# Row-by-diagonal products in 64x64 quarters of the array, with crossed sums in PSUM banks of their own

### What is the reference?

```python
def peer_layer(h, w_q, subkeys, u_tab, v_tab):
    q = (h @ w_q).reshape(bsz, seq_len, PEER_HEADS, 2, PEER_HALF)
    s = jnp.einsum('blhpd,hpkd->blhpk', q, subkeys).astype(jnp.float32)
    s_top, i_top = lax.top_k(s, PEER_TOPK)
    ...
    idx = i1 * PEER_N_KEYS + i2
    gate = jax.nn.softmax(score, axis=-1)
    ...
    def expert_block(args):
        hb, ib, gb = args
        u = u_tab[ib]
        act = jax.nn.gelu(jnp.einsum('td,ted->te', hb, u))
        return jnp.einsum('te,ted->td', gb * act, v_tab[ib])
```

### What does the change do?

The 128x128 diagonal product becomes products of 64x64 quarters. `fold` is two 64x64 identities, one above the other, and a row's diagonal is stored as 128x64. A "straight" row uses the quarters (0,0) and (1,1) of the array and sums in `py`; a "crossed" row uses the quarters (0,1) and (1,0) and sums in `pz`, with the two halves of the tokens exchanged. Batches take their rows in pairs, one straight and one crossed; only batches 0 to 10 of the third tile have all rows straight. At a tile's end ScalarE copies `pz` out and TensorE adds it to `py` with its halves exchanged back (`swap`). PSUM is one tensor of eight banks, laid out anew: the later projection units (u >= 6) use one bank per half instead of two alternating pairs, the branch products of a step share one bank and are released together, and query and score products use banks 0 and 1. VectorE sums no rows, and the loops over batches are unrolled.

```diff
-BY_DVE = {b: 4 if b < EARLY + 4 else 3 for b in range(EARLY, EARLY + 4 + 8)}
+CROSSED_FROM = {TILES - 2: 11}
...
-        diag = sb("diag", [P, RING, P])
-
-        pf = ctx.enter_context(nc.psum_tensor("pf", [P, 4, 512], F32))
-        px = ctx.enter_context(nc.psum_tensor("px", [P, D], F32))
-        py = ctx.enter_context(nc.psum_tensor("py", [P, D], F32))
+        diag = sb("diag", [P, RING, 64])
+        fold = sb("fold", [P, 64])
+
+        ps = ctx.enter_context(nc.psum_tensor("ps", [P, 8, 512], F32))
+        po = ps[:, 2, :]
+        px = ps[:, 2:4, :].rearrange("p b n -> p (b n)")
+        pz = ps[:, 4:6, :].rearrange("p b n -> p (b n)")
+        py = ps[:, 6:8, :].rearrange("p b n -> p (b n)")
...
+        def crossed(j, b):
+
+            return b >= CROSSED_FROM.get(j, 0)
...
+        def late_bank(g, half):
+
+            return ps[:, 4, :] if g == 0 and half == 1 else ps[:, 3, :]
...
-            return pf[:, 2 + e, :] if f < 2 else pf[:, 2 * e:2 * e + 2, :].rearrange("p b n -> p (b n)")
+            return ps[:, e, :] if f < TILES - 1 else ps[:, 3 * e:3 * e + 2, :].rearrange("p b n -> p (b n)")
```

ScalarE:

```diff
-                for s in range(BATCH - by_dve(n)):
-                    activation(diag[:, BATCH * u + s, :], ident[:], ACT.Copy,
+                for s in range(BATCH):
+                    activation(diag[:, BATCH * u + s, :], fold[:], ACT.Copy,
                                scale=coef[:, u, s:s + 1]).then_inc(diag_ready, 1)
...
                 eng.wait_ge(v_done, SEL * (j + 1))
-                link(activation(h2[:, j % 2, :], py[:], ACT.Square, accum_out=ss2[:, 1:2]))
+                copy(spare, pz).then_inc(swap_ready, 1)
+                eng.wait_ge(swapped, j + 1)
+                link(activation(h2[:, j % 2, :], py, ACT.Square, accum_out=ss2[:, 1:2]))
```

VectorE:

```diff
-                for k in range(2):
-                    eng.wait_ge(br_mm, 2 * n - 1 + k)
-                    s = sg[:, 2 * P * k:2 * P * (k + 1)]
-                    link(dve.tensor_tensor(s, s, pf[:, 1 + k, 0:2 * P], ALU.mult))
-                    dve.tensor_tensor(mixT[:, k, :], s[:, 0:P], s[:, P:2 * P], ALU.add).then_inc(mix_ready, 1)
+                eng.wait_ge(br_mm, n)
+                link(dve.tensor_tensor(sg[:], sg[:], ps[:, 1, :], ALU.mult))
+                s = sg[:].rearrange("p (k g n) -> p k g n", k=2, g=2)
+                dve.tensor_tensor(mixT[:], s[:, :, 0, :], s[:, :, 1, :], ALU.add).then_inc(mix_ready, 1)
...
-                for i in range(by_dve(n)):
-                    s, k = BATCH - by_dve(n) + i, by_dve_before(n) + i
...
-                        dve.scalar_tensor_tensor(out=acc, in0=row, scalar=coef[:, u, s:s + 1], in1=acc,
-                                                 op0=ALU.mult, op1=ALU.add).then_inc(acc_done, 1)
...
+            dve.tensor_tensor(fold[:], ident[:, 0:64], ident[:, 64:128], ALU.add).then_inc(s_fold, 1)
```

TensorE:

```diff
+            def late_half(g, u, half):
+
+                n = width(g)
+                slot = u % WR
+                k = 2 * (6 * g + u - 6) + half
+                if half == 0:
+                    weight(slot, first_turn(g) + u // WR)
+                    if u == 6:
+                        eng.wait_ge(c_ev, 6 * g + 6)
+                if (g > 0 and k > 12) or k % 12 >= 2:
+                    eng.wait_ge(p_ev, k if g > 0 else k - 1)
+                for c in range(DC):
+                    ins = mm(late_bank(g, half)[:, 0:n], w_unit[slot][:, c, half * P:(half + 1) * P],
+                             hT[:, c, lo(g):lo(g) + n], start=(c == 0), stop=(c == DC - 1))
+                ins.then_inc(p_mm, 1)
...
-                if f == 1:
-
-                    eng.wait_ge(acc_done, sum(BY_DVE.values()))
-                    for half in range(2):
-                        mm(py[:, 512 * half:512 * half + 512], ident[:], acc[:, 512 * half:512 * half + 512],
-                           start=False, stop=False, skip_group_check=True)
...
+            def product(slot, half, k, cross, first):
+
+                src, dst = slice(64 * k, 64 * k + 64), slice(64 * (k ^ cross), 64 * (k ^ cross) + 64)
+                sums = (pz if cross else py)[dst, 512 * half:512 * half + 512]
+                return mm(sums, diag[src, slot, :], rows[src, slot, D + 512 * half:D + 512 * half + 512],
+                          start=first, stop=False, skip_group_check=True)
+
             def batch(j, b, u):
 
                 n = NBATCH * j + b
-                for s in range(BATCH - by_dve(n)):
-                    eng.wait_ge(diag_ready, BATCH * n - by_dve_before(n) + s + 1)
-                    for half in range(2):
-                        ins = mm(py[:, 512 * half:512 * half + 512], diag[:, BATCH * u + s, :],
-                                 rows[:, BATCH * u + s, D + 512 * half:D + 512 * half + 512],
-                                 start=False, stop=False, skip_group_check=True)
-                    ins.then_inc(v_done, 1)
...
+                for s in range(0, BATCH, 2):
+                    eng.wait_ge(diag_ready, BATCH * n + s + 2)
+                    straight, other = BATCH * u + s, BATCH * u + s + 1
+                    if crossed(j, b):
+                        first = s == 0 and b == CROSSED_FROM.get(j, 0)
+                        for half in range(2):
+                            product(straight, half, 0, 0, False)
+                            ins = product(straight, half, 1, 0, False)
+                            if half == 1:
+                                ins.then_inc(v_done, 1)
+                            product(other, half, 0, 1, first)
+                            ins = product(other, half, 1, 1, first)
+                        ins.then_inc(v_done, 1)
+                    else:
+                        for slot in (straight, other):
+                            for half in range(2):
+                                product(slot, half, 0, 0, False)
+                                ins = product(slot, half, 1, 0, False)
+                            ins.then_inc(v_done, 1)
+
+            def swap(j):
+
+                eng.wait_ge(swap_ready, j + 1)
+                for half in range(2):
+                    for k in range(2):
+                        src, dst = slice(64 * k, 64 * k + 64), slice(64 - 64 * k, 128 - 64 * k)
+                        ins = mm(py[dst, 512 * half:512 * half + 512], fold[src, :],
+                                 spare[src, 512 * half:512 * half + 512], start=False, stop=True,
+                                 skip_group_check=True)
+                ins.then_inc(swapped, 1)
```

More of the change, by code:

```diff
@@ L16 @@
-from contextlib import ExitStack, contextmanager
+from contextlib import ExitStack
 import concourse.bass as bass
@@ L68, in link @@
         ins.then_inc(self.sem, 1)
[L69 to L78, removed]
+        self.eng.wait_ge(self.sem, self.k)
 def hybrid_block(nc, xT, x, g1, cw, g2, gf, sk, weights, table, out):
@@ L195, in hybrid_block @@
         diag_ready = sem("diag_ready")
-        acc_done = sem("acc_done")
+        swap_ready = sem("swap_ready")
+        swapped = sem("swapped")
+        p_mm = sem("p_mm")
+        p_ev = sem("p_ev")
+        s_fold = sem("s_fold")
         v_done = sem("v_done")
@@ L257, in nothing, with weave @@
             pass
-        def weave(chain, f, batch, before, after, links):
+        def weave(f, batch, before, after):
             peer = f > 0
             first = EARLY if f == 1 else 0
-            per = links["batch"] * peer
             def step(phase, b, u, *args):
@@ L301, in weave @@
             at += 2
-            with chain.loop(TURN_G - 1, links["gates"] + 2 * per) as i:
+            for i in range(TURN_G - 1):
                 before.get("gate units", nothing)(f, 1 + i)
@@ L311, in weave @@
             if peer:
-                with chain.loop(2, 4 * (links["topk"] + per)) as i:
+                for i in range(2):
                     for s in range(4):
@@ L329, in weave, with tail, program @@
                     after.get("topk", nothing)(0, h, h % 4, h // 4)
[L331 to L340, removed]
+        def tail(j, batch):
+            for b in range({0: NBATCH, TILES - 1: 0}.get(j, WOVEN), NBATCH):
+                batch(j, b, b % 2)
+        def program(batch, before, after):
+            weave(0, batch, before, after)
             for j in range(TILES):
@@ L344, in program @@
                 if j < TILES - 1:
-                    weave(chain, j + 1, batch, before, after, links)
-                tail(chain, j, batch, links)
+                    weave(j + 1, batch, before, after)
+                tail(j, batch)
                 after.get("tile", nothing)(j)
@@ L460, in proj, with early_half @@
                 for u in units:
-                    proj_unit(g, u)
+                    if u < 6:
+                        proj_unit(g, u)
+                    else:
+                        if g == 0:
+                            late_half(g, u, 0)
+                        late_half(g, u, 1)
+            def late_half(g, u, half):
```

(58 more changed lines are left out.)

92 lines of the change are left out of this document (39 added, 53 removed).

### Where does the old version spend its time?

The page is one execution under the profiler, slowest core; times in us unless marked ns, Lnnn a source line. Parts: engine busy times, 40 slices in busy tenths (PEclk is TensorE's granted clock), DMA queues, the critical chain, the costliest instruction groups (busy, mean ns, idle before and its releaser), DMA issues.

```text
span 1962.3 us, 20748 instructions
## 1 busy us (share of the span) xinstructions
PE 1649.8 (84%) x6516; PEld 986.4 (50%) x6516; DVE 1169.0 (60%) x3386; ACT 353.4 (18%) x1015; POOL 586.9 (30%) x520
## 2 busy tenths in 40 slices
PE   8996889989987779999778689999777776777776
PEld 7885456657554435656345236666344332323322
DVE  1216885884467866543588645644487755555554
ACT  1311201222121123211111123211211111111111
POOL 0001221332422224432322334433222334344441
PEclk9998899999998889999889899999888878888888
DMA  7378788989998789999989888899987689989996
GB/s 285 131 289 325 278 312 329 343 352 378 422 421 335 289 335 362 378 384 422 387 321 347 327 362 346 329 408 422 399 326 257 258 347 378 377 361 368 380 374 257
DMA packets 95037, 672.12 MB, mean 343 GB/s; under 512 B 10608, under 2 KB 12656, under 8 KB 13936
## 3 DMA queue, kind: packets, MB, share of 16 engines
q0 software_dynamic: 73728, 536.90, 69.6%
q1 hardware_dynamic: 19040, 128.53, 16.6%
q10 hardware_dynamic: 2192, 5.77, 0.8%
HBM read 669.07 MB, written 2.10 MB: 342 GB/s over the span
## 4 chain that ended last, share of the span: by engine, by line
PE 51%; DVE 22%; DMA 16%; issue 6%; ACT 2%; POOL 1%; DVEq 0%; ACTq 0%; POOLq 0%
PE py L968 26%; DMA rows<-table,idx 16%; PE pf L827 7%; DVE rows L734 6%; PE pf L898 5%; PE pf L909 2%; PE pf L820 2%; PE px L921 2%; PE pf L857 2%; PE px L871 1%; PE pf L840 1%; PE pf L852 1%; DVE hit L713 1%; PE pf L940 1%; DVE picked L719 1%
## 5 line engine op out<-in xcount | busy, mean ns | idle before, releaser
L968 PE MATMUL py<-rows,diag 128*128 128x512 f32 x1888 | 934.3, 652 | 247.9 <-ACT diag L424 247.7
L406 POOL DMA_INDIRECT rows<-table,idx x512 | 585.8, 1144 | 1347.3 <-PE py L968 1023.7
L734 DVE CUSTOM_DVE_ANT_0 rows<-rows,h 128x1024 f32<-128x1024 f32 x512 | 611.1, 1223 | 342.9 <-DMA rows<-table,idx 329.4
L968 PEld LDWEIGHTS py<-rows,diag 128*128 128x128 f32 x1888 | 384.8, 209 | 753.7 <-issue 452.6
L424 ACT ACTIVATE g_exp<-g_arg 128x4 f32<-128x4 f32 x128 | 26.2, 205 | 905.0 <-DVE g_arg L743 905.0
L424 ACT ACTIVATE diag<-ident,coef 128x128 f32<-128x128 f32 x472 | 151.4, 390 | 87.9 <-DVE coef L747 87.1
L827 PE MATMUL pf<-hT,wring 128*128 128x144 f32 (+1 forms) x640 | 146.9, 389 | 1.4 <-DVE hT L599 1.4
L940 PEld LDWEIGHTS pf<-cs,wring 128*128 128x128 f32 x1024 | 122.8, 197 | 18.1 <-issue 16.3
L940 PE MATMUL pf<-cs,wring 128*128 128x128 f32 x1024 | 123.7, 281 | 4.7 <-ACT cs L424 4.7
L827 PEld LDWEIGHTS pf<-hT,wring 128*128 128x128 f32 x640 | 100.0, 190 | 43.7 <-issue 2.2
L898 PEld LDWEIGHTS pf<-hT,wring 128*128 128x128 f32 x1024 | 117.3, 193 | 7.2 <-issue 7.2
(11 more groups left out here) (114 smaller groups left out, 1164.2 us busy)
## 6 DMA issues: line engine op xcount, KB each, us to landing
wring<-weights SPq DMA_DIRECT2D x120, 1024.0 KB, 8.3
rows<-table,idx POOLq DMA_INDIRECT x512, 9.2
x<-x ACTq DMA_DIRECT2D x4, 512.0 KB, 7.8
out<-x ACTq DMA_DIRECT2D x4, 512.0 KB, 7.7
hT<-xT ACTq DMA_DIRECT2D x1, 1536.0 KB, 8.3
sk_sb<-sk SPq DMA_DIRECT2D x1, 1024.0 KB, 18.6
hT<-xT SPq DMA_DIRECT2D x1, 576.0 KB, 4.4
g_b<-g SPq DMA_DIRECT2D x1, 512.0 KB, 14.6
```

The costliest lines, as they stand in the source:

```text
L406: nc.gpsimd.indirect_dma_start(out=rows[:, slot, :], out_offset=None, in_=table, in_offset=bass.IndirectOffsetOnAxis(ap=idx[:, j % 2, at:a ...
L734: ins = dve.tensor_tensor_reduce(out=rows[:, slot, 0:D], in0=rows[:, slot, 0:D], in1=h2[:, j % 2, :], scale=1.0, scalar=0.0, op0=ALU.mult, ...
L968: ins = mm(py[:, 512 * half:512 * half + 512], diag[:, BATCH * u + s, :], rows[:, BATCH * u + s, D + 512 * half:D + 512 * half + 512], sta ...
```

### What were the times without the change?

| | |
|---|---|
| time, median of 3 runs | 1962.98 us (1962.91 to 1964.93) |
| the profiled execution: its time, its span | 1964.07 us, 1962.3 us |
| PE busy | 1649.8 us (84%), 6516 instructions |
| PE weight loads busy | 986.4 us (50%) |
| DVE busy | 1169.0 us (60%) |
| ACT busy | 353.4 us (18%) |
| moved | 672.12 MB, mean 343 GB/s; of 40 slices of the span the highest has 422 GB/s |
| granted TensorE clock, mean | 0.921 |
| chain that ended last, by engine | PE 51%, DVE 22%, DMA 16% |
| the chain's largest lines | product `py` L968 26%, gathers 16% |

### Faster or slower?

New time over old: 1.0116, so slower.

The changed kernel takes 1986.36 us (median of 4 runs, 1982.45 to 1988.66) where the kernel before, beside it, takes 1963.95 us: a ratio of 1.0116, interval 1.0094 to 1.0138. It is 1.2% slower; the forecast was 1883 us. The profiled execution has a span of 1986.1 us. All ratios here leave out one execution in a slow state: 2302 us at a granted clock of 0.635, in the run with the later convolution and the added products.

A forecast was written before the change was run, and what follows sets the result against it. It took TensorE as nearly full in the interleaved stretches, VectorE and transfers close behind, transfers pacing the last tile. Gains of 48, 20, 12 and 14 us less 14 us of costs gave 80 us less: 1883 us, between 1815 and 1950.

The forecast's parts named there:

- 20 us saved in the first gathering window, where VectorE is rid of its sums: First gathering window: 20 us less, because VectorE no longer sums rows there.
- Two rows in the time of one: Row products on TensorE: four quarters at once, 0.9 us a row instead of 1.78, relieving TensorE of about 400 us.
- 48 us in three woven windows and 12 us around the top-k: Three interleaved 200 us windows: 16 us each as the rate rises from 385 towards 420 GB/s; top-k stretches: 12 us.
- 14 us in the last tile: Last tile: 14 us less as slots come free sooner, though pauses and shorter bursts lower the clock.
- 14 us of costs: Set against the gains: folding at four tile ends, 3 us each, and the coarser gate hand-over, 2 us.
- The way to the other side that was named: Only two quarters overlap, a row stays 1.78 us, 40 rows add 71 us on full TensorE stretches; about 2020 us; slower 0.13.

### Why was the prediction wrong?

It forecast 80 us less; the kernel became 22 us slower (1986.4 for 1964.0 us). The main cause lies in the first tile, in the steps that weave its rows with the later projection units (each unit is two halves that VectorE convolves or multiplies once ScalarE has copied them out of PSUM): there a step went from 15.9 to 20.3 us.

**The main cause, and its proof.** Before, such a unit had two banks, one for each half, and both halves ran ahead of a batch's products. With PSUM laid out anew one bank is left for both, and the second half moved behind the products. That closed a ring through three engines: second half on TensorE, copy on ScalarE, convolution on VectorE, the next batch's dot products, exponential, diagonals, next products. Two queues close it: VectorE works the convolution ahead of the next batch's dot products, and ScalarE copies the unit's first half ahead of the batch's exponential. Each queue undone alone left a step at about 20 us and gave 0 to 8 us (1984.8 us with only the copy moved, 1978.0 with only the convolution moved); both undone gave 23 us by the medians and 21 by the ratios (1963.5 us), a step of 17.3 us with no wait before the products, and the ratio to the kernel before fell from 1.0116 to 1.0007. That is as much as the whole measured loss, which is itself a balance: 8.3 us lost ahead of the first gather, 39.6 up to the 65th and 6.5 from the last tile on, 31 won in between. The second half stayed behind the products in all these runs; putting it back ahead of them was not tried. The forecast gave the new layout of PSUM no price.

**"20 us saved in the first gathering window, where VectorE is rid of its sums": wrong, and of the wrong sign.** This is the step of the sum that failed: up to the 65th gather that window lost 39.6 us. Some 26 us of it are the ring's (the stretch of gathers 33 to 64 is 158.4 us long with the ring and 132.2 without). For the rest, TensorE and not VectorE held the path there: without the ring TensorE works through a whole step with no wait, so those 40 rows were better off on VectorE. With both queues undone, handing the rows back to VectorE takes another 10.6 us off (1952.9 us). While the ring was closed the same sums were worth 4 us at most (1981.7 us, not clear of the noise), as TensorE was waiting anyway. With both queues undone and the sums handed back the first tile takes 508.9 us from its first gather to the next tile's, as much as before the change (510.5).

**"Two rows in the time of one": right at full clock.** Four rows take 3.66 us instead of 7.1; with two quarters at a time they take 7.08. The Trainium skill says, in "TensorEngine Tiling (Array Packing)" under Tiling Modes, that tiles work independently and can load weights and multiply in parallel; the trace agrees, by those numbers. The size of the relief was off: 234 us of TensorE's busy time instead of 400. At 0.92 us a crossed and 1.77 us a straight row, 512 rows would need 506 us (468 x 0.915 + 44 x 1.77); they took 686 us. The mean granted clock fell from 0.921 to 0.846, and where it was lowest, at 0.70 in the last tile, four rows took 5.7 us on the mean.

**"48 us in three woven windows and 12 us around the top-k": about half of it came.** From the 65th gather on the first three tiles won 31 us. Little of that is the crossing's: with nearly all rows straight (two of the four quarters at a time) and everything else as changed, the second tile took 443.4 us instead of 433.9, and the third 443.8 instead of 443.6 (in the third, 44 of 128 rows are straight either way). In the second tile crossing took 20 us off TensorE in a stretch of some 100 us, and only 4 us off the stretch, at 392 GB/s without and 393 with it. The forecast wanted a rise towards 420 GB/s, read from the best slices of 422; the rate did not rise, and the transfers' share there was already 0.96 to 0.99, which points to them as the limit. What the other 20 us or so come from was not isolated.

**"14 us in the last tile": 6.5 us were lost.** The forecast saw that shorter bursts would lower the clock, and set its price too low. It had taken a burst of 8.58 us beside one of 7.13 for four rows at half the rate; 1.45 us more is about one row (1.78 us) at half the rate. With quarters TensorE has half the work and idles longer (140 us before the products between 1600 and 1900 us, where it was 82), and the products of four rows fell only from 8.2 us to 5.7 on the mean, where 3.66 are enough at the full clock: most of such a burst ran at the lower of the two clock levels. The slots come free hardly sooner. Constant products added behind each batch, which do no work for the output, raised the clock from 0.70 to 0.96 in the stretch from 1693 to 1784 us and took 17 us off (1969.0 us). The Trainium skill's "TensorE: Matmul & The Clock Gate" has in Part 1 that the array's clock gate has a full and a half state, set by how busy the engine has been; the pair of runs, 0.70 and 0.96, agrees. In that stretch the transfers' share rose from 0.95 to 0.98 and the rate from 370 to 389 GB/s, so the share of 0.92 before, which the forecast read as transfers setting the pace, left room. The kernel before was not given such products.

**"14 us of costs": the tile's end right, the hand-over too small.** At the end of the last tile the copy of the crossed sums and their folding put 3.05 us between the last products and the squares (1976.98 to 1980.03 us), for 3 forecast; the other three tile ends were not read apart. The gate hand-over (the branch products of a gate step are now released together), put at 2 us, costs 1.4 us in each of the first tile's four gate steps, where no batch hides it (timeline of TensorE, after):

```profile
104.83 3.67 PE L943 MATMUL ps<-wring,mixT 128*128 128x512 f32 x8 [1.40 <-DVE mixT L677]
...
120.62 3.67 PE L943 MATMUL ps<-wring,mixT 128*128 128x512 f32 x8 [1.40 <-DVE mixT L677]
```

That is 5.6 of the 8.3 us lost before the first gather. It was read from the trace and not tried alone.

**The way to the other side that was named**, only two quarters overlapping and about 2020 us, was not what happened: all four overlap, and the kernel is slower for a reason that was not on the list. The figure does not follow from its terms either: 71 us for the 40 rows and 14 us of costs on top of 1963 us would be 2048 us if all of it were on the path. The kernel as changed with nearly all rows straight, where two quarters work at a time, took 2035.6 us.

### What carries over to other kernels?

When a change takes a PSUM bank from a stage, follow what its eviction now stands before in each engine's program order: a half that moves behind another engine's work can close a ring, and undoing one queue of a ring with two shows little (here 0 and 8 us of 23), so undo both before dropping the theory. Relief of a busy engine is worth only what the next limit leaves: here 20 us less TensorE work bought 4 us. And work taken from TensorE can be paid back by its clock where it then idles between bursts: in the last tile a clock of 0.70 instead of 0.96 cost 17 us.

### What was not expected of the hardware?

Two quarters of the array that write the same PSUM bank, on different partitions and from different rows of the array, ran as a pair without delay: 7.08 us for four straight rows of 32 records, 221 ns a record, where sixteen records of the whole array took 7.13 us, 446 ns a record. Four quarters over two banks came to 114 ns a record. And in the last tile less work for TensorE (47.0 us busy in a stretch of some 90 us, 63.8 before) shortened the products of four rows from 8.2 us only to 5.7 on the mean, not to half, as the clock fell with it, from 0.87 to 0.70.
